# Order of the loads at the start of the delta heads: heads 4 and 5 and the state-space store ahead of the first scans' keys and values

## What was changed

Calls in SyncE's program are put in another order. Those for heads 4 and 5 come before the first scans' loads, and so does the store of the state-space output. The remaining loop begins at KEEP = 6. No transfer, wait or instruction of another engine is added or taken away.

```diff
@@ -1386,11 +1386,13 @@
                 load_prepare(2)
                 load_prepare(3)
                 load_inv(1)
+                load_prepare(4)
+                load_prepare(5)
+                sp.dma_start(A["ys"], mix[:, :, 0:D]).then_inc(s_ys, 16)
                 for load in (load_outside, load_window, load_scan):
                     load(0)
                     load(1)
-                sp.dma_start(A["ys"], mix[:, :, 0:D]).then_inc(s_ys, 16)
-                for h in range(4, GDN_H):
+                for h in range(KEEP, GDN_H):
                     load_prepare(h)
                 for p in range(1, PAIRS):
                     if p + 1 < PAIRS:
```

## What the kernel has to compute

```python
    def step(state, inp):
        u_i, w_i, qk_i, q_i, k_i, l_i = inp
        v_new = u_i - w_i @ state
        o_i = q_i @ state + qk_i @ v_new
        state = state * l_i[..., None, None] + jnp.swapaxes(k_i, -1, -2) @ v_new
        return state, o_i
```

```python
    o = gated_delta_scan(q, k, v, ...) + seq_flip(gated_delta_scan(seq_flip(q), seq_flip(k), seq_flip(v), ...))
    y_b_grp = (rms_norm(o, gdn_norm_w) * jax.nn.silu(gate...)).reshape(bsz, s, GDN_INNER)
    return jnp.concatenate([y_a, y_b_grp], axis=-1).astype(x.dtype) @ w_out
```

## The kernel as it stood

| | us |
|---|---|
| median of 3 runs | 1502.66 (1500.97 to 1504.54) |
| the profiled execution, own time | 1516.95 |
| its span on the slowest core, core 4 | 1515.2 |
| spans of the other cores | 1488.5 to 1508.2 |
| TensorE busy | 1359.5 (90%) |
| VectorE busy | 850.9 (56%) |
| ScalarE busy | 675.1 (45%) |
| GpSimd busy | 226.7 (15%) |

### Profiler output for the unedited kernel

One profiled execution on the slowest core, in us unless ns is written; L12 is line 12 of the kernel. 1 busy time (PEld: TensorE's weight loads), 2 busy tenths in 40 slices (PEclk: granted clock), 3 DMA queues, 4 the chain that ended last, 5 costly groups with the idle time before them and its releaser, 6 DMA issues. The chain is left out here.

```text
span 1515.2 us, 20672 instructions; the slowest of 8 cores (1488.5 to 1515.2 us)
## 1 busy us (share of the span) xinstructions
PE 1359.5 (90%) x7930; PEld 1214.7 (80%) x7930; DVE 850.9 (56%) x1613; ACT 675.1 (45%) x1275; POOL 226.7 (15%) x326
## 2 busy tenths in 40 slices
PE   6999989999999697439889996999999999989897
PEld 6999989999999354328878885779889988877685
DVE  3756567665665588642665445665344344434786
ACT  3634355654555365443634423423323332135673
POOL 0000000000000472488544000400000000013000
PEclk9999999888889899656779677999999999986999
DMA  7323344433125620760123132534333332383693
GB/s 219 123 81 104 99 132 123 132 116 114 61 79 164 202 67 0 221 184 1 36 74 89 42 102 91 222 133 156 123 113 137 137 114 84 100 289 119 206 344 122
DMA packets 92209, 191.54 MB, mean 126 GB/s; under 512 B 5320, under 2 KB 67912, under 8 KB 78544
## 3 DMA queue, kind: packets, MB, share of 16 engines
q1 hardware_dynamic: 58192, 166.50, 34.0%
q10 hardware_dynamic: 33920, 23.73, 4.9%
HBM read 164.34 MB, written 25.87 MB: 126 GB/s over the span
## 5 line engine op out<-in xcount | busy, mean ns | idle before, releaser
L110 PE MATMUL ps<-in_xh,in_wh 128*128 128x388 f32 (+3 forms) x752 | 250.7, 335 | 15.6 <-DVE in_wl L612 11.1
L674 DVE SCALAR_TENSOR_TENSOR in_cacc<-in_cbuf,in_cw,in_cacc 128x128 f32<-128x128 f32 (+1 forms) x664 | 218.3, 405 | 79.3 <-ACT in_cacc L526 77.3
L112 PE MATMUL ps<-in_xh,in_wl 128*128 128x388 f32 (+3 forms) x752 | 247.2, 331 | 0.0
L111 PE MATMUL ps<-in_xl,in_wh 128*128 128x388 f32 (+3 forms) x752 | 247.1, 331 | 0.0
L110 PEld LDWEIGHTS ps<-in_xh,in_wh 128*128 128x128 f32 (+2 forms) x752 | 147.4, 196 | 16.8 <-DVE in_wl L612 11.1
L2307 DVE TENSOR_TENSOR l_wl<-l_raw,l_wh 128x2048 fp32r<-128x2048 f32 x40 | 92.3, 2310 | 104.9 <-ACT l_wh L2230 104.9
L111 PEld LDWEIGHTS ps<-in_xl,in_wh 128*128 128x128 f32 (+2 forms) x752 | 147.6, 196 | 0.4
L112 PEld LDWEIGHTS ps<-in_xh,in_wl 128*128 128x128 f32 (+2 forms) x752 | 147.2, 196 | 0.3
L2230 ACT ACTIVATE l_wh<-l_raw 128x2048 fp32r<-128x2048 f32 x40 | 76.4, 1911 | 87.3 <-PE ps L112 82.7
L620 DVE TENSOR_TENSOR in_wl<-in_raw,in_wh 128x2048 fp32r<-128x2048 f32 (+1 forms) x26 | 59.3, 2280 | 82.1 <-ACT in_wh L475 82.1
L110 PE MATMUL ps<-l_mh,l_wh 128*128 128x384 f32 (+2 forms) x272 | 89.2, 328 | 3.5 <-DVE l_ml L2335 3.5
(11 more groups left out here) (363 smaller groups left out, 3022.1 us busy)
## 6 DMA issues: line engine op xcount, KB each, us to landing
l_raw<-arg_w SPq DMA_DIRECT2D x32, 1024.0 KB, 5.2
in_raw<-arg_w_in SPq DMA_DIRECT2D x25, 1024.0 KB, 7.0
l_w<-arg_w SPq DMA_DIRECT2D x24, 1024.0 KB, 12.5
scr<-in_tok ACTq DMA_DIRECT2D x26, 512.0 KB, 4.0
l_raw<-arg_w_out SPq DMA_DIRECT2D x8, 1024.0 KB, 6.7
w_kv<-arg_w SPq DMA_DIRECT2D x8, 1024.0 KB, 9.3
ahead<-fall SPq DMA_DIRECT2D x8, 704.0 KB, 6.3
kt<-in_sil ACTq DMA_DIRECT2D x8, 512.0 KB, 3.2
```

What stands on the lines that cost most here:

```text
L110: pe.matmul(out, wh, xh, start=first, stop=False)
L111: pe.matmul(out, wh, xl, start=False, stop=False)
L112: return pe.matmul(out, wl, xh, start=False, stop=last)
L674: ins = dve.scalar_tensor_tensor(out=out, in0=src, scalar=weight(v, j), in1=out, op0=ALU.mult, op1=ALU.add)
```

## On the chip

Change in run time: -0.48%.

| | before | changed |
|---|---|---|
| median of the runs, us | 1506.38 (17 runs) | 1500.19 (17 runs) |
| ratio | | 0.9952, 95% interval 0.9930 to 0.9974 |
| profiled execution, own time | 1516.95 | 1495.45 |
| span of the slowest core | 1515.2 (core 4) | 1493.7 (core 7) |

The kernel became faster, by 0.48% or 7.2 us of 1506.38 (3.9 to 10.5). The forecast was 5.2 us and 1497.5 us, from a median of three runs; with more runs the kernel before stands at 1506.38, so the saving is to be compared, not the sum. The range of the forecast, 1494.5 to 1499.6, is a saving of 3.1 to 8.2 us; 7.2 lies in it, and 5.2 lies inside the interval of the measurement.

A forecast was written before the change was run, and what follows sets the result against it. At L1761 of pair 0, VectorE's masks of heads 4 and 5 ended 5.97 us after GpSimd's substitution on core 4. A gap of 5.7 less 0.5 gave 1502.66 - 5.2 = 1497.5 us, range 1494.5 to 1499.6.

The forecast's parts named there:

- Heads 4 and 5 come earlier: Preparation of heads 4 and 5: both move by about 14.8 us, making VectorE ready for L1761 at 661.3.
- Only the gap can be won: At L1761 of pair 0, core 4: VectorE is 5.97 us later than GpSimd, and that is all to be won.
- The 18.5 us wait: ScalarE's wait for sums between 606 and 676 us; claimed to be mostly covered by GpSimd's substitution.
- GpSimd beside more VectorE work: First substitution: head 5's masks now fall inside it and lengthen two GpSimd instructions by some 0.2 each, 0.4 us.
- the 1.1 us: First substitution: hold of GpSimd by head 5's two products under the full port rule, making the gain 4.8 instead of 5.5.
- The first scans' loads are covered: Scan loads on SyncE's queue: last issued at 656.3, there by 670.6, 34 us of cover before the outside solve; costs nothing.
- The slower rival: Finish of pair 0: TensorE idles 18.4 us, its clock fails to rise, net +7.2 us, 1509.9; chance 0.09.
- The slowest core and the sum: Whole kernel: the slowest core's saving at L1761 carries to the total, 5.2 us, giving 1497.5 us.
- a gap of 5.7 less 0.5: At L1761: gap taken between core 4's and the middle of the others, 5.4, less 0.5, so 5.2 us.
- so the shift passes: Behind L1761 of pair 0: GpSimd keeps 17 us of slack at pair 1, so the earlier time carries through.

The follow-up runs named there:

- cut_before: Kernel before, with rounds 10 to 19 of GpSimd's first substitution cut to one element each; ratio to before 0.9999.
- cut_after: Changed kernel, with rounds 10 to 19 of GpSimd's first substitution cut to one element each; ratio to before 0.9886.
- early_after: Changed kernel, with head 1's blocks gathered and turned earlier so the first substitution starts sooner; ratio to before 0.9890.
- heads_only: Changed kernel, but the store of the state-space output stays behind the first scans' loads; ratio to before 0.9941.
- after_again: The changed kernel measured once more, unaltered, as a yardstick; ratio to before 0.9918.
- after_third: The changed kernel measured again, unaltered, as a yardstick beside the earlier-start version; ratio to before 0.9951.
- scans_last: Changed kernel, with the first scans' loads put behind heads 6 and 7 as well; ratio to before 0.9946.
- store_only: Kernel before, with only the store moved ahead of the first scans' loads, heads 4 and 5 behind them; ratio to before 0.9990.
- head4_only: Changed kernel, but head 5's keys and sums stay behind the first scans' loads; ratio to before 1.0012.

## Afterwards

### Why the prediction held, and where it did not

- **Heads 4 and 5 come earlier.** Counted from the substitution's start, I had head 4's ramp at 639.3 - 632.75 = 6.6 us, head 5's at 13.4, and VectorE ready at 28.6. Core 7 shows 618.81 - 613.79 = 5.0, 627.86 - 613.79 = 14.1, and 641.91 - 613.79 = 28.1. This step held.
- **Only the gap can be won.** The 18.5 us wait was worth 5 us. It held on all cores (gap 4.99 on average, 0.04 after), and cut_before and cut_after show it from the other side.
- **GpSimd beside more VectorE work.** I took 0.4 us; the substitution grew from 37.48 to 37.68 us in the changed kernel, 0.2, and to 37.8 in others. The sign was right, the size on average half. Head 5's products do what was forecast; core 7, L1732 on VectorE, then GpSimd in the first and in the second substitution:

```profile
636.93 0.95 DVE L1732 TENSOR_TENSOR gd_qk<-gd_qk,ge 128x384 f32<-128x384 f32 x1
```

```profile
636.67 0.80 POOL L1424 TENSOR_TENSOR xt<-gd_low,gd_inv 128x247 f32<-128x247 f32 x1
637.55 0.86 POOL L1427 TENSOR_TENSOR gd_inv<-gd_inv,xt 128x247 f32<-128x247 f32 x1
...
664.91 0.62 POOL L1424 TENSOR_TENSOR xt<-gd_low,gd_inv 128x247 f32<-128x247 f32 x1
665.62 0.67 POOL L1427 TENSOR_TENSOR gd_inv<-gd_inv,xt 128x247 f32<-128x247 f32 x1
```

GpSimd takes 0.80 us instead of 0.62 and 0.86 instead of 0.67, so 0.2 more each, and VectorE's own product takes 0.95 instead of 0.56. The rule of the Trainium skill, page "SBUF — State Buffer" (Who interferes with whom), that a VectorE instruction with two SBUF inputs contends with a GpSimd instruction that reads SBUF holds in kind. But the 1.1 us that a hold of the ports for the whole length of both products would cost did not appear. With still more of VectorE's masks inside the substitution, in early_after, it grew to 38.4.
- **The first scans' loads are covered.** They came later than I worked out: the last was issued 640.46 - 613.79 = 26.7 us behind the substitution's start, not 656.3 - 632.75 = 23.6, since the 14 issues behind the store took 18.7 us instead of 15.4. It cost no wait: from 640 to 760 us no engine on any core of the changed kernel waits for one of these loads or for the store.
- **The slower rival.** TensorE did idle longer before the finish, 19.05 us by its trace against 9.13 and my 18.4. The clock rose all the same: in the first and second stretch of 6 us after L1761 it is 0.50 and in the third 0.61 to 0.89, on all 104 cores of the thirteen executions, with both heads early or not. The rival fell.
- **The slowest core and the sum.** Here is the miss. I carried a gap of 5.7 less 0.5, so 5.2 us, over to the total. From phase start to L1761 the eight cores give 69.0 less 63.9 to 64.5, so 4.5 to 5.1 us, in the four executions of the changed kernel and heads_only (one execution of the kernel before stands against them; with cut_before's 70.4 in its place it is 5.9 to 6.5). This term was right within what two executions differ by. But the total fell by more. The result by itself, 7.2 us with 3.9 to 10.5, does not show it; the three measurements of the change, 0.9952, 0.9918 and 0.9951, weighted by their intervals, give 0.9944 (0.9927 to 0.9961), which is 5.9 to 11.0 us. The traces say where: I set the time behind L1761 as unchanged ("so the shift passes. The phases after it start at a barrier and have no clock of their own"), and it got shorter. Over the 64 cores of the eight executions with both heads early it is 833.6 us on average (spread of one core 5.4), over the 40 cores of the five others 836.5 (5.7). The difference is 3.0 us with an error of 1.1, if each core counts as independent.

Part of this lies in the stretch from L1761 of pair 0 to L1761 of pair 1, 49.4 us against 50.7. Its length comes in steps with the granted clock. Two cores of the changed kernel, stretches of 12 us from L1763 on; columns as in the earlier trace rows. Core 1, where it takes 47.5 us:

```profile
652.42:664.42 12.00, 7.86 (x36) 0.50 0.58 157
664.42:676.42 12.00, 11.65 (x97) 0.92 0.01 2
676.42:688.42 12.00, 9.50 (x131) 1.00 0.00 1
688.42:700.42 12.00, 8.80 (x48) 1.00 0.01 3
```

Core 7, where it takes 52.3 us:

```profile
651.53:663.53 12.00, 7.87 (x36) 0.50 0.61 168
663.53:675.53 12.00, 11.77 (x92) 0.86 0.01 2
675.53:687.53 12.00, 10.71 (x126) 0.71 0.01 1
687.53:699.53 12.00, 11.20 (x39) 0.50 0.00 1
```

On core 1 the clock stays at its full level of 2.4 GHz through the outside scan; on core 7 it falls to 1.2 GHz while the finish is still under way. The shortest form (under 48.6 us) came on 7 of 40 cores without both heads early and on 30 of 64 with them. This stretch explains 1.3 of the 3.0 us; the rest, 1.7 with an error of 1.0, lies behind L1761 of pair 1 and was not followed. Why the clock is kept more often is open: it may be the longer idle stretch ahead, the moment at which L1761 falls, or the small number of executions, as the cores of one execution need not be independent. No run here takes these apart.

### What to carry to other kernels

A long wait is worth at most its distance to the next chain that ends at the same instruction: list every chain that meets there, and take the difference of their ends, not the wait. In a load queue, order the loads by when their first user needs them; the loads moved back here had 30 us and more of cover, and the ones moved forward had none. Once one chain is shortened, look at once at the other: an edit that was worth nothing before (the earlier start of the substitution) moved L1761 by 7.5 to 8.0 us after.

### What was not expected of the hardware

- The same work took 47 to 48.5, 49 to 50, 51 or 52 to 54 us from L1761 to L1761 of the next pair, in step with the mean granted clock of that stretch: 0.85 to 0.86 in the shortest form, 0.76 to 0.80 at 49 to 50 us, 0.63 to 0.69 in the two longest, over all 104 cores. A change of 5 us in this kernel is therefore as large as what one core differs from another in one stage, and single spans cannot show it; the distance of two marks ahead of that stage can: the gap is 0.03 to 0.04 us on all 40 cores of the changed kernel, after_again, after_third, heads_only and scans_last, and 4.1 to 7.8 us on the eight of store_only.
- Moving half of a group can be worse than moving none: L1761 came 6.1 us later in head4_only than before, though head 4's loads came first. What the end of the chain waits for is the last load that it needs, and that one moved back by 9.9 us (23.5 less 13.6).
